# A two-layer decoder trunk on one core: the first norm's scales as the first transfer, x's later chunks turned inside slot 0, slots 4 to 6 cast ahead of x's squares

## The diff under test

The scales of the mixers' norms become a transfer of their own, first in SyncE's queue, and get a transpose and a copy of their own; the other small vectors follow later. TensorE turns x's chunk 1 directly behind chunk 0, chunk 2 between the two halves of slot 0, and chunk 3 behind slot 0 (it was behind slot 1). The high and low parts of x are signalled per tile (high: waited for per pair). ScalarE casts slot 4 ahead of the first square, slot 5 between the squares and slot 6 behind them; VectorE makes the low parts of slots 4 and 5 ahead of the norm's reciprocal, and that of slot 6 once, in the loop. Every product and sum is computed as before.

```diff
@@ -293,6 +293,7 @@
         hg_mean = sem("hg_mean")
         out_stored = sem("out_stored")
         dve_chain = sem("dve_chain")
+        mix_loaded = sem("mix_loaded")
         vec_loaded = sem("vec_loaded")
         pool_chain = sem("pool_chain")
         turned = sem("turned")
@@ -336,6 +337,8 @@
             def first_half(a):
                 return raw[:, 0, 1024 * a:1024 * (a + 1)].rearrange("p (k c) -> p k c", k=2)
 
+            sp.dma_start(vrows[V_MIX:V_MIX + 32, :], mix_norm.rearrange("l (t p) -> (l t) p", p=P)
+                         ).then_inc(mix_loaded, 16)
             load_x(0)
             sp.dma_start(first_half(0), wide_rows(ab_w_in[0], 0, VB, 2)).then_inc(raw_first, 16)
             load_x(1)
@@ -479,20 +482,19 @@
                 return nc.scalar.activation(out_, in_, ACT.Sqrt, bias=eps[:, 0:1], scale=scale)
 
 
-            for src, at, n in ((mix_norm.rearrange("l (t p) -> (l t) p", p=P), V_MIX, 32),
-                               (ffn_norm.rearrange("l (t p) -> (l t) p", p=P), V_FFN, 32),
+            for src, at, n in ((ffn_norm.rearrange("l (t p) -> (l t) p", p=P), V_FFN, 32),
                                (lb_logits.rearrange("l (t p) -> (l t) p", p=P), V_LB, 16),
                                (hg_out_norm, V_HGN, 1)):
                 sc.dma_start(vrows[at:at + n, :], src).then_inc(vec_loaded, 16)
             sc.wait_ge(vec_T, 1)
-            copy(vecs[:], aux[:, 3, 0:V_ALL]).then_inc(vecs_ready, 1)
+            copy(vecs[:, 0:V_FFN], aux[:, 2, 0:V_FFN]).then_inc(vecs_ready, 1)
             sc.wait_ge(vecs_ready, 1)
+
             def h_hi_of(c):
                 sc.wait_ge(x_T, c + 1)
                 for d in range(4):
-                    ins = nc.scalar.mul(act[:, 4 * c + d, 0, :], start_bank(2 * c + d // 2)[:, d % 2, :],
-                                        vecs[:, V_MIX + 4 * c + d:V_MIX + 4 * c + d + 1])
-                ins.then_inc(h_hi, 1)
+                    nc.scalar.mul(act[:, 4 * c + d, 0, :], start_bank(2 * c + d // 2)[:, d % 2, :],
+                                  vecs[:, V_MIX + 4 * c + d:V_MIX + 4 * c + d + 1]).then_inc(h_hi, 1)
 
             h_hi_of(0)
             sc.wait_ge(raw_first, 16)
@@ -501,10 +503,13 @@
             sc.wait_ge(raw_loaded[0], 16)
             copy(hi[:, 0, 1024:], raw[:, 0, 1024:]).then_inc(hi_ready, 1)
             split(Count(1))
+            sc.wait_ge(vec_T, 2)
+            copy(vecs[:, V_FFN:], aux[:, 3, V_FFN:V_ALL]).then_inc(vecs_ready, 1)
             h_hi_of(2)
             split(Count(2))
             h_hi_of(3)
             split(Count(3))
+            split(Count(4))
             for h in range(2):
                 if h == 0:
                     for c in range(4):
@@ -512,6 +517,7 @@
                 else:
                     sc.wait_ge(row_sq, 1)
                 nc.scalar.activation(junk, xn[:, h, :], ACT.Square, accum_out=rows[:, h:h + 1]).then_inc(row_sq, 1)
+                split(Count(5 + h))
             sc.wait_ge(ident_made, 1)
             sc.wait_ge(row_sq, 2)
             root(rows, rows, 1.0 / D).then_inc(row_rms, 1)
@@ -541,7 +547,8 @@
 
             for v in range(2):
                 for c in range(4):
-                    split(Count(S_V[v] + c + RING))
+                    if v == 1 or c == 3:
+                        split(Count(S_V[v] + c + RING))
                     sb_after(S_V[v] + c)
                 for p in (2 * v, 2 * v + 1):
                     for j in range(4):
@@ -722,14 +729,12 @@
                 V.tensor_tensor(xs, xs, bank(job), ALU.add).then_inc(job_emptied, 1)
 
             def h_lo(c):
-                ve.wait_ge(h_hi, c + 1)
                 for d in range(4):
-                    ins = V.scalar_tensor_tensor(act[:, 4 * c + d, 1, :], start_bank(2 * c + d // 2)[:, d % 2, :],
-                                                 vecs[:, V_MIX + 4 * c + d:V_MIX + 4 * c + d + 1],
-                                                 act[:, 4 * c + d, 0, :].bitcast(F32), ALU.mult, ALU.subtract)
-                    if d < 3:
-                        chain.link(ins)
-                ins.then_inc(h_ready, 1)
+                    ve.wait_ge(h_hi, 4 * c + 2 * (d // 2) + 2)
+                    V.scalar_tensor_tensor(act[:, 4 * c + d, 1, :], start_bank(2 * c + d // 2)[:, d % 2, :],
+                                           vecs[:, V_MIX + 4 * c + d:V_MIX + 4 * c + d + 1],
+                                           act[:, 4 * c + d, 0, :].bitcast(F32), ALU.mult, ALU.subtract
+                                           ).then_inc(h_ready, 1)
 
             h_lo(0)
             ve.wait_ge(hi_first, 1)
@@ -744,7 +749,10 @@
             split(Count(2))
             h_lo(3)
             split(Count(3))
-
+            split(Count(4))
+            split(Count(5))
+
+            ve.wait_ge(vecs_ready, 2)
             V.tensor_tensor(lbs[:, 1, :], vecs[:, V_LB:V_LB + HEADS], vecs[:, V_LB + HEADS:V_LB + 2 * HEADS],
                             ALU.subtract).then_inc(lb_diff, 1)
             ve.wait_ge(row_rms, 1)
@@ -793,11 +801,13 @@
             for v in range(2):
                 for c in range(4):
                     s = S_V[v] + c
+                    if v == 1 or c == 2:
+                        split(Count(s + RING))
                     if c == 3:
-                        ve.wait_ge(row_rstd, 1)
                         need(ve, sb_pv, 2 * v)
                         keep_values(values, Count(s), Count(J_V[v]), WIDE)
-                    split(Count(s + RING))
+                        if v == 0:
+                            split(Count(s + RING))
                     sb_after(s)
                 for p in (2 * v, 2 * v + 1):
                     for j in range(4):
@@ -1220,27 +1230,30 @@
                 ins.then_inc(slot_used, 1)
 
             pe.wait_ge(ident_made, 1)
+            pe.wait_ge(mix_loaded, 16)
+            nc.tensor.transpose(aux[:, 2, 0:V_FFN], vrows[0:V_FFN, :], ident[0:V_FFN, 0:V_FFN]).then_inc(vec_T, 1)
             turn_x(0)
-            pe.wait_ge(vec_loaded, 4 * 16)
+            turn_x(1)
+            pe.wait_ge(vec_loaded, 3 * 16)
             nc.tensor.transpose(aux[:, 3, 0:V_ALL], vrows[0:V_ALL, :], ident[0:V_ALL, 0:V_ALL]).then_inc(vec_T, 1)
-            turn_x(1)
             for v in range(2):
                 for c in range(4):
                     s = S_V[v] + c
                     if s == 0:
-                        pe.wait_ge(h_ready, 1)
                         pe.wait_ge(lo_first, 1)
+                        pe.wait_ge(h_ready, 2)
                         wide_tiles(0, 0, act, 0, (0, 1))
+                        pe.wait_ge(vecs_ready, 1)
+                        turn_x(2)
+                        pe.wait_ge(h_ready, 4)
                         pe.wait_ge(lo_ready, 1)
                         wide_tiles(0, 0, act, 0, (2, 3)).then_inc(slot_used, 1)
                     else:
                         if v == 0:
-                            pe.wait_ge(h_ready, c + 1)
+                            pe.wait_ge(h_ready, 4 * (c + 1))
                         wide(s, J_V[v], act, 4 * c, c == 0, c == 3)
                     if s == 0:
-                        turn_x(2)
-                    if s == 1:
-                        pe.wait_ge(vecs_ready, 1)
+                        pe.wait_ge(vecs_ready, 2)
                         turn_x(3)
                     sb_after(s)
                 for p in (2 * v, 2 * v + 1):
```

## What the kernel has to compute

```python
def rms_norm(x, gain):
    x32 = x.astype(jnp.float32)
    y = x32 * lax.rsqrt(jnp.mean(x32 * x32, axis=-1, keepdims=True) + RMS_EPS)
    return (y * gain.astype(jnp.float32)).astype(x.dtype)

def hybrid_ab_mixer(h, w_in, lower_bound, hg_out_norm, w_out):
    proj = h @ w_in                       # (256, 2048) @ (2048, 7168)
    qa, fa, ia, ga, qb, kb, vb = jnp.split(proj, AB_SPLITS, axis=-1)
    ...                                   # gated recurrence on qa, fa, ia, ga; attention on qb, kb, vb
    return jnp.concatenate([o_a, o_b], axis=-1) @ w_out

def reference(x, mix_norm, ffn_norm, final_norm, ab_w_in, lb_logits, hg_out_norm, ab_w_out,
              pool_w, pool_scale, ffn_w_gate, ffn_w_up, ffn_w_down):
    lower_bounds = jnp.cumsum(jax.nn.softmax(lb_logits.astype(jnp.float32), axis=0), axis=0)
    for layer in range(DEPTH):            # DEPTH = 2
        h = rms_norm(x, mix_norm[layer])
        ...                               # layer 0: hybrid_ab_mixer, layer 1: multiscale_pool_mixer
        x = x + mix.astype(x.dtype)
        h = rms_norm(x, ffn_norm[layer])
        x = x + swiglu(h, ffn_w_gate[layer], ffn_w_up[layer], ffn_w_down[layer]).astype(x.dtype)
    return rms_norm(x, final_norm)
```

## The kernel as it stood

| what | before |
|---|---|
| time, median of 3 runs | 1991.27 us (1991.07 to 1992.24) |
| profiled execution, its time | 1991.37 us |
| profiled execution, its span | 1988.7 us |
| TensorE (PE) busy | 1963.4 us, 99% |
| VectorE (DVE) busy | 1087.8 us, 55% |
| ScalarE (ACT) busy | 801.7 us, 40% |
| 16 DMA engines busy | 56% |
| mean granted TensorE clock | 0.996 |

### Its profile

How to read it: one execution, slowest core, us unless ns; L and a number is a source line. 1 busy time by engine, 2 the same in 40 slices (tenths; PEclk the granted TensorE clock), 3 DMA queues, 4 the chain that set the end, 5 groups by cost and what they waited for, 6 DMA issues and landing times.

```text
span 1988.7 us, 21826 instructions
## 1 busy us (share of the span) xinstructions
PE 1963.4 (99%) x9435; PEld 1647.9 (83%) x9435; DVE 1087.8 (55%) x856; ACT 801.7 (40%) x633; POOL 23.8 (1%) x85
## 2 busy tenths in 40 slices
PE   7999999999999999999999999999999999999997
PEld 6888999988888888888888887888888888888886
DVE  5557788865454444544444556545444445444553
ACT  5444344345443333333333345433333333333342
POOL 1000000030000000000000000000000000000000
PEclk9999999999999999999999999999999999999998
DMA  7655444465555566555565555455565655565551
GB/s 248 208 174 164 152 156 148 150 209 171 191 189 191 190 192 195 190 185 191 193 196 189 190 185 170 154 189 190 187 213 189 195 190 190 190 195 190 190 189 57
DMA packets 206280, 364.13 MB, mean 183 GB/s; under 512 B 5665, under 2 KB 54898, under 8 KB 205938
## 3 DMA queue, kind: packets, MB, share of 16 engines
q1 hardware_dynamic: 206064, 362.83, 55.7%
q10 hardware_dynamic: 130, 0.04, 0.0%
HBM read 360.75 MB, written 2.10 MB: 182 GB/s over the span
## 4 chain that ended last, share of the span: by engine, by line
PE 98%; ACT 1%; DVE 0%; DMA 0%; issue 0%; ACTq 0%; DVEq 0%
PE main L1183 53%; PE main L1190 26%; PE main L1122 8%; PE main L1124 4%; PE aux L1129 2%; PE aux L1269 1%; PE main L1219 1%; PE main L1217 1%; PE main L1218 1%; DMA vrows<-in_hg_out_norm 0%; ACT mid L514 0%; ACT hi L461 0%; PE aux L1143 0%; PE aux L1144 0%; PE aux L1286 0%; PE aux L1142 0%
## 5 line engine op out<-in xcount | busy, mean ns | idle before, releaser
L705 DVE TENSOR_TENSOR lo<-raw,hi 128x2048 fp32r<-128x2048 f32 x339 | 776.7, 2292 | 708.0 <-ACT hi L461 707.7
L461 ACT CAST hi<-raw 128x2048 fp32r<-128x2048 f32 (+1 forms) x341 | 648.9, 1904 | 951.2 <-PE main L1190 855.9
L1183 PE MATMUL main<-hi,act 128*128 128x512 f32 x2992 | 713.0, 390 | 0.0
L1183 PEld LDWEIGHTS main<-hi,act 128*128 128x128 f32 x2992 | 559.9, 188 | 117.2 <-issue 1.9
L1183 PE MATMUL main<-hi,mid 128*128 128x512 f32 x1664 | 396.3, 390 | 0.0
L1190 PE MATMUL main<-lo,act 128*128 128x512 f32 x1496 | 369.5, 389 | 0.0
L1183 PEld LDWEIGHTS main<-hi,mid 128*128 128x128 f32 x1664 | 311.2, 188 | 64.6 <-issue 0.5
L1190 PEld LDWEIGHTS main<-lo,act 128*128 128x128 f32 x1496 | 280.8, 188 | 58.3
L1122 PE MATMUL main<-act,hi 128*128 128x512 f32 x640 | 230.3, 403 | 3.8 <-DVE lo L705 3.8
L1190 PE MATMUL main<-lo,mid 128*128 128x512 f32 x832 | 205.5, 389 | 0.0
L1190 PEld LDWEIGHTS main<-lo,mid 128*128 128x128 f32 x832 | 156.2, 188 | 32.4
(11 more groups left out here) (124 smaller groups left out, 671.9 us busy)
## 6 DMA issues: line engine op xcount, KB each, us to landing
raw<-in_ffn_w_gate SPq DMA_DIRECT2D x88, 1024.0 KB, 5.1
raw<-in_ffn_w_up SPq DMA_DIRECT2D x88, 1024.0 KB, 5.1
raw<-in_ffn_w_down SPq DMA_DIRECT2D x88, 1024.0 KB, 5.0
raw<-in_ab_w_in SPq DMA_DIRECT2D x55, 1024.0 KB, 5.1
raw<-in_ab_w_out SPq DMA_DIRECT2D x16, 1024.0 KB, 5.1
raw<-in_pool_w SPq DMA_DIRECT2D x4, 1024.0 KB, 5.5
xn<-in_x SPq DMA_DIRECT2D x4, 512.0 KB, 8.3
out<-xn SPq DMA_DIRECT2D x2, 768.0 KB, 4.2
```

Of the source, the lines that this page charges most:

```text
L461: return nc.scalar.copy(out_, in_)
L705: V.tensor_tensor(lo[:, s.place, :], raw[:, s.place, :], hi[:, s.place, :].bitcast(F32), ALU.subtract).then_inc(lo_ready, 1)
L1183: mm(o, lhs[:, k0 + n, c, h * P:(h + 1) * P], w_hi, start=(first and c == 0 and n == 0), stop=False)
```

## Timing with the edit

Change in run time: -0.39%.

| what | before | after |
|---|---|---|
| time, median of 6 runs | 1990.84 us (1990.18 to 1992.24) | 1983.16 us (1982.53 to 1983.39) |
| span of the profiled execution | 1988.7 us | 1980.8 us |
| TensorE busy | 1963.4 us | 1960.4 us |
| mean granted clock | 0.996 | 0.997 |

The ratio is 0.9961, with a 95% interval of 0.9949 to 0.9973: 7.7 us less, and between 5.4 and 10.1 us by the interval.

A forecast was written before the change was run, and what follows sets the result against it. TensorE, busy 99%, was taken as the bound. Removed wait 3.8, slow stretch behind it 1.4 and earlier start 0.5 summed to 5.7 us saved, giving 1985.4 us, between 1983.6 and 1987.2.

The forecast's parts named there:

- The wait of 3.8 us: TensorE's wait for slot 4's low part, claimed removed by casting slot 4 right behind slot 3: 3.8 us.
- only change places: Turns of x's chunks 3 and 4 on TensorE: claimed merely reordered, with no gain counted; fourth chunk lands near 18.
- The slow stretch behind the wait: Matmuls behind slot 4's wait, 2.95 us at granted clock 0.51: claimed to return to full pace, saving 1.4 us.
- The start: Ahead of the first weight matmul: first low part of weights begins at 10.76 instead of 11.43; 0.5 us counted.
- 0.7 us for VectorE's low parts of x following ScalarE pair by pair: At the start, first low part of weights can begin when its cast ends, 10.76 instead of 11.43: 0.7 us.
- charged 0.2 for the scales' extra transfer ahead of x: At the start, the extra transfer may take back up to 0.5 of the 0.7 us, leaving 0.5 counted.
- The strongest objection of the prediction: Later squares and root delay first job's emptying or slot 7; TensorE waits as long: 1991 us; within 0.2% had 0.07.

## Review

### Why the direction was right and the size too small

**What made the kernel faster.** One wait, and what the clock did behind it. Before, TensorE stood idle for 3.8 us ahead of slot 4, for a low part that waited on a cast that ScalarE reached at 38.99 us, behind squares, roots and table loads. That wait was traced three times, in two executions of the kernel before and in one with ten transposes added ahead of it. In two of the three the matmuls behind it ran at a granted clock of 0.50 (1.2 GHz) for 5.3 us, and in one for 2.95 us. Nothing of the wait is left after. The kernel before with only two turns of x moved took 1984.75 us against 1991.21, and with only the casts of slots 4 to 6 moved 1984.28 against 1990.97, so either removes about 6.6 of the 7.7 us. The other 1.1 us of the medians goes with the earlier start, which the traces put at 0.9 us; that is less than the intervals of these times, some 2 us to either side, can tell apart.

**The wait of 3.8 us: right in size, too narrow in cause.** The prediction put the end of this wait down to the casts moved ahead of x's squares. They suffice, but so does the other half. With the casts in their old order and the new start kept, the kernel took 1983.48 us, against 1983.16 with both, and had no wait at slot 4. The chain of causes ran one step further back than the prediction followed it: squares, roots and cast came late because ScalarE had idled 7.28 and 2.98 us for x's third and fourth chunk, whose turns stood behind slots 0 and 1. These are ScalarE's rows in the first trace of the kernel before, with the idle time ahead of each chunk in brackets, and the first square:

```profile
22.23 1.57 ACT L493 ACTIVATE act<-aux,vecs 128x256 fp32r<-128x256 f32 x4 [7.28 <-PE aux L1129]
...
28.59 1.57 ACT L493 ACTIVATE act<-aux,vecs 128x256 fp32r<-128x256 f32 x4 [2.98 <-PE aux L1129]
...
31.83 1.94 ACT L514 ACTIVATE mid<-xn 128x2048 fp32r<-128x2048 f32 x1
```

The prediction said that the turns "only change places". With x's last chunk turned behind slot 0, ScalarE scales it at 21.4 to 22.0 us in place of 28.59, and the old order of casts has slot 4's low part ready about 1.5 us ahead of TensorE. The two halves of the change therefore don't add: each removes the same wait.

**The slow stretch behind the wait: a term sized from one execution, and too small.** The prediction took 1.4 us from a stretch of 2.95 us. Each microsecond at 1.2 GHz costs 1.4 / 2.95 = 0.47. The same kernel traced once more had 5.28 us at 0.50 there, and the kernel with added transposes 5.35; by the same rate that is 2.5 us each, and the mean of the three 2.1 us. From the start of slot 4 to the end of the span the three traces took 1.3, 2.5 and 2.6 us more than the kernel after, so nothing else in that part changed. The Trainium skill, "TensorE: Matmul & The Clock Gate", section "What's actually happening", says that what decides on the clock runs freely and does not start anew with the kernel, so that the number of slow matmuls differs from run to run. The traces agree that the number varies: at its start the kernel before had a slow stretch of 5.9 us in one trace and 3.2 in the other, and behind the same wait of 3.8 us the three traces have 2.95, 5.28 and 5.35 us.

**The start: 0.5 us forecast, about 0.9 to 1.1 measured.** The first trace of before and that of after show 12.79 and 11.66 us for the first weight matmul. Five traces with the old start had 12.43 to 12.79 (mean 12.64), two with the new one 11.66 and 11.81, so 0.9 us by means. The prediction counted 0.7 us for VectorE's low parts of x following ScalarE pair by pair (with the pairs undone in the kernel after, the first weight matmul came at 12.34, 0.68 us later: right) and charged 0.2 for the scales' extra transfer ahead of x. That charge was wrong in sign. x was turned from 5.77 in place of 5.54, 0.23 later, but x wasn't what ScalarE waited for: the copy of all the scales ended at 8.23, and x had been turned at 7.48. With their own first transfer the scales are copied by 3.81, and ScalarE starts at 7.84 in place of 8.26. In place of a charge of 0.2 this was a gain, of 0.4 us in these two traces and of 0.2 us by the means of all (five with the old start 8.10, three with the new scales 7.91).

**The first slow stretch: not forecast, and by its mean not shown to have changed.** In the two traces it shrank from 5.9 to 2.7 us, worth 1.5 us, and that made the spans differ by 7.9. But kernels with the old start also had 3.0 (twice) and 3.2 us, and kernels with the new start 5.4 (twice). What speaks for a link between the gap ahead of the first weight matmul and the slow stretch behind it is the kernel before with ten transposes in that gap: its weight matmuls ran at full pace from 12.77 us on, and the time fell from 1990.97 to 1988.70 us. The change closes part of the same gap, from 2.67 to 1.13 us; whether that shortens the stretch on average, seven traces don't settle.

**The sum again.** 3.8 + 2.1 + 0.9 = 6.8 us, where 5.7 was forecast; 7.7 was measured, with an interval of 5.4 to 10.1. What failed is the size of two terms: the slow stretch behind the wait (1.4 us forecast, 2.1 by the mean of three traces) and the start (0.5 forecast, 0.9 measured). They make 1.1 of the 2.0 us that the sum fell short. A further 0.3 us of the miss is the starting value: 1985.4 + 5.7 is 1991.1, and the median of the kernel before came out at 1990.84. The last 0.9 us stay open. By the medians most of it lies with the wait and the slow stretch behind it, as removing these alone gave 6.5 and 6.7 us where 3.8 + 2.1 make 5.9; a stretch that is mostly as long as in two of the three traces would account for 0.4 us, a shorter first slow stretch would fit as well, and so would the interval alone. The strongest objection of the prediction, that later squares and roots would hold up the first job's emptying or slot 7, came to nothing: the root ends at 35.0 us after, and TensorE waits for nothing behind its first weight matmul.

### What to carry to other kernels

When an engine is late with something, follow its own idle time back before moving its work: here the turns of two chunks of x (eight transposes each) in another place on TensorE gave 6.5 us, three casts moved on ScalarE gave 6.7, and both together with the earlier start 7.7. When a term rests on the clock behind a wait, one trace gives one draw: the same wait was followed by 2.95 and by 5.28 us at 1.2 GHz, so price it with a range, here 1.4 to 2.5 us, and widen the forecast by that. Of two inputs to an instruction charge only the one that lands last.

### What the hardware showed that was not expected

Keeping TensorE busy with ten useless transposes in a gap of 2.7 us made a 2 ms kernel faster by 2.3 us (ratio 0.999, 0.9981 to 0.9999), as the matmuls behind the gap then took 0.39 us in place of 0.63 from the second on. In the second trace of the kernel before the clock was at its upper level when the first weight matmul started (0.47 us at 12.56) and fell right behind it, to 0.50 from 13.30 to 16.50, while TensorE was busy without a break. TensorE had been idle for 2.58 us just ahead of that matmul. So a fall can come after work has resumed.

And a matter of reading: over the first slow stretch of the first trace the clock column (the third number from the right) reads 1.00, while the matmuls take 0.63 us:

```profile
12.79:18.68 5.89, 5.89 (x14) 4.65 (x15) 4.76 (x6) 2.17 (x2) 0.00 (x0) 1.00 1.05 387
```

```profile
17.62 0.63 PE L1204 MATMUL main<-hi,act 128*128 128x512 f32 x1
```

In the second trace the same 0.63 us stand at 0.50. Near the start of a trace, durations of one shape tell more than the column.
